# Three attentions: the value products of two neighbouring query tiles as one product of 256 columns

### What does this kernel compute?

```python
# 1. causal with a decay ("fox"): 16 heads, 1024 keys, 8 query blocks
s = einsum('bhqd,bhkd->bhqk', qi, kt) + fqi[..., None] - fk[:, :, None, :]
s = where(kpos[None, :] <= qpos[:, None], s, -inf)
o = einsum('bhqk,bhkd->bhqd', softmax(s), vt)
...
# 2. window: 8 heads, own block and its two neighbours, and 256 context keys, with a sink;
#    two further query blocks see the context keys alone
p = softmax(concat([where(mask, q @ k.T * scale, NEG_INF), sink]))[..., :-1]
...
# 3. dense ("mla"): 8 heads, 8 query blocks, 1280 keys, score width 96
o = softmax(q @ k_all.T * scale) @ v_all
```

### Which lines change?

Two neighbouring query tiles (steps s-1 and s) get their transposed probabilities side by side in `t_buf`, and the value products of both are issued together, in every second round of TensorE's loop. Key blocks that both tiles have are one matmul of 256 moving columns; the others stay matmuls of 128 columns behind them. In the window attention the shared blocks come first in the list. The turning, the placing, the scores and the spread stay in their rounds.

```diff
--- before.py
+++ after.py
@@ -1795,7 +1795,7 @@
         G = goff[s] + g
         n = len(steps[s].groups[g])
         eng.wait_ge(tr[r], G + 1)
-        to = t_buf[:, :, g, 0:n * P].rearrange("p e (n r q) -> p e n r q", r=2, q=P // 2)[:, :, :, r]
+        to = t_buf[:, :, 4 * g:4 * g + n, s % 2, r * (P // 2):(r + 1) * (P // 2)]
         of = cr.bank[4 + r].rearrange("p (e n q) -> p e n q", e=2, q=P // 2)[:, :, 0:n]
         copy(to, of).then_inc(te[r], 1)
 
@@ -1879,20 +1879,25 @@
                                             start=True, stop=True, skip_group_check=True)
                 last.then_inc(pv, 1)
 
-            def values(G):
-
-                s = step_of[G]
-                s_, g = steps[s], G - goff[s]
-                if g == 0 and s % 2 == 0 and s >= 4:
+            def values(s):
+
+                if s >= 5:
                     pe.wait_ge(ev, s // 2 - 1)
-                o = o_bank(s)[:, s % 2 * P:(s % 2 + 1) * P]
-                for n, blk in enumerate(s_.groups[g]):
+                two = steps[s - 1:s + 1]
+                common = [n for n in range(len(two[0].pv)) if n < len(two[1].pv) and two[0].pv[n][2] == two[1].pv[n][2]]
+                alone = [(n, i) for i in range(2) for n in range(len(common), len(two[i].pv))]
+                o = o_bank(s)
+                for g in range(len(two[1].groups)):
+                    pe.wait_ge(te[0], goff[s] + g + 1)
+                    pe.wait_ge(te[1], goff[s] + g + 1)
+                    for n in [n for n in common if n // 4 == g]:
+                        for h in range(2):
+                            nc.tensor.matmul(o[h * HD:(h + 1) * HD, 0:2 * P], two[1].pv[n][1](h), t_buf[:, h, n].rearrange("p i q -> p (i q)"),
+                                             start=(n == 0), stop=(n == len(common) - 1), skip_group_check=True)
+                for n, i in alone:
                     for h in range(2):
-                        if n == 0:
-                            pe.wait_ge(te[h], G + 1)
-                            pe.wait_ge(te[1 - h], G + 1)
-                        nc.tensor.matmul(o[h * HD:(h + 1) * HD], s_.pv[blk][1](h), t_buf[:, h, g, n * P:(n + 1) * P],
-                                         start=(blk == 0), stop=(blk == len(s_.pv) - 1), skip_group_check=True)
+                        nc.tensor.matmul(o[h * HD:(h + 1) * HD, i * P:(i + 1) * P], two[i].pv[n][1](h), t_buf[:, h, n, i],
+                                         start=False, stop=True, skip_group_check=True)
 
             for s in range(NS + 3):
                 np_ = len(steps[s].pieces) if s < NS else 0
@@ -1912,8 +1917,8 @@
                         turn(goff[s - 2] + 1)
                 if s >= 3:
                     spread(s - 3)
-                for g in range(ng):
-                    values(goff[s - 2] + g)
+                if ng and s % 2:
+                    values(s - 2)
 
         @block.scalar
         def _(act):
@@ -2043,7 +2048,7 @@
 def block_fox(cr):
     OT = cr.at(A_OT, KT, SEQ)
     qa, ka, vb, zb, nf = fox_home(cr)
-    s_buf, t_buf = cr.at(20480, 3, 2, SEQ), cr.at(8192, 2, 2, 512)
+    s_buf, t_buf = cr.at(20480, 3, 2, SEQ), cr.at(6144, 2, NT, 2, P)
     own_b, r_buf = cr.at(34816, 3, 2, P), cr.at(35584, 2, 2 * P)
 
     steps = []
@@ -2062,7 +2067,7 @@
                     terms.append((i * P, z, lambda h, n=n: own_b[:, n % 3, h], True))
                 pieces.append(Piece(a, z, lambda h, a=a, z=z, b=b: [ka[HD * h:HD * h + HD, b, a:z]], terms))
             steps.append(Step(p, lambda h, b=b, i=i: [qa[HD * h:HD * h + HD, b, i * P:(i + 1) * P]], pieces,
-                              [(j * P, lambda h, b=b, j=j: vb[:, b, j, HD * h:HD * h + HD]) for j in range(i + 1)],
+                              [(j * P, lambda h, b=b, j=j: vb[:, b, j, HD * h:HD * h + HD], j) for j in range(i + 1)],
                               OT[:, p, i // 2 * 2 * P:(i // 2 + 1) * 2 * P]))
 
     def own(s):
@@ -2945,24 +2950,25 @@
     nc = cr.nc
     OT = cr.at(A_H, 4, NTOK)
     qa, ka, vb, band, sinks = window_home(cr)
-    s_buf, t_buf, r_buf = cr.at(30720, 3, 2, 640), cr.at(34560, 2, 2, 512), cr.at(36608, 2, 2 * P)
+    s_buf, t_buf, r_buf = cr.at(30720, 3, 2, 640), cr.at(25600, 2, 5, 2, P), cr.at(36608, 2, 2 * P)
     g = HW_ // 2
     late = first_x(cr, cr.dram("x_rows", [NTOK, D]))
     steps = []
     for p in range(g):
         for i in range(NTC):
-            pieces, pv, w = [], [], 0
+            pieces, near, w = [], [], 0
             if i < NT:
                 b0, b1 = max(i - 1, 0), min(i + 1, NT - 1) + 1
                 w, lo = (b1 - b0) * P, (b0 - i + 1) * P
                 pieces.append(Piece(0, w, lambda h, b0=b0, b1=b1: [ka[HD * h:HD * h + HD, b0 * P:b1 * P]],
                                     [(0, w, lambda h, lo=lo, w=w: band[:, lo:lo + w], False)]))
-                pv += [((b - b0) * P, b) for b in range(b0, b1)]
+                near = [((b - b0) * P, b) for b in range(b0, b1)]
             pieces.append(Piece(w, w + CTX, lambda h: [ka[HD * h:HD * h + HD, SEQ:NTOK]],
                                 [(w, w + CTX, lambda h: band[:, 3 * P:5 * P], False)]))
-            pv += [(w, NT), (w + P, NT + 1)]
+            shared = [c for c in near if c[1] // 2 == i // 2]
+            pv = shared + [(w, NT), (w + P, NT + 1)] + [c for c in near if c not in shared]
             steps.append(Step(p, lambda h, p=p, i=i: [qa[HD * h:HD * h + HD, p % 2, i * P:(i + 1) * P]], pieces,
-                              [(c, lambda h, b=b: vb[:, b, HD * h:HD * h + HD]) for c, b in pv],
+                              [(c, lambda h, b=b: vb[:, b, HD * h:HD * h + HD], b) for c, b in pv],
                               OT[:, p, i // 2 * 2 * P:(i // 2 + 1) * 2 * P]))
 
     def sink(s, h):
@@ -4199,7 +4205,7 @@
     t_d = cr.dram("c_T", [512, NTOK])
     OT = cr.at(A_OT, KT, SEQ)
     qa, ka, vb = mla_home(cr)
-    s_buf, t_buf, r_buf = cr.at(24320, 3, 2, NTOK), cr.at(7168, 2, 3, 512), cr.small[:, 380:892].rearrange("p (n q) -> p n q", n=2)
+    s_buf, t_buf, r_buf = cr.at(24320, 3, 2, NTOK), cr.at(5120, 2, NTC, 2, P), cr.small[:, 380:892].rearrange("p (n q) -> p n q", n=2)
     none = cr.small[:, 892:893]
     late = [(OT[:, 4:KT], t_d.rearrange("(k p) n -> p k n", p=P)[:, :, 0:SEQ]),
             *first_x(cr, cr.dram("x_rows", [NTOK, D]))]
@@ -4211,7 +4217,7 @@
             for a, z in ((SEQ, NTOK), (0, SEQ // 2), (SEQ // 2, SEQ)):
                 pieces.append(Piece(a, z, lambda h, a=a, z=z, b=b: [ka[b][HD * h:HD * h + QKC // 2, j, a:z] for j in range(2)], [(a, z, lambda h, w=z - a: none.broadcast_to([P, w]), False)], True))
             steps.append(Step(p, lambda h, b=b, i=i: [qa[b][HD * h:HD * h + QKC // 2, j, i * P:(i + 1) * P] for j in range(2)], pieces,
-                              [(j * P, lambda h, b=b, j=j: vb[b][:, j, HD * h:HD * h + HD]) for j in range(NTC)],
+                              [(j * P, lambda h, b=b, j=j: vb[b][:, j, HD * h:HD * h + HD], j) for j in range(NTC)],
                               OT[:, p, i // 2 * 2 * P:(i // 2 + 1) * 2 * P]))
     attention(cr, "mla", steps, lambda p: mla_loads(cr, p), 1, late, s_buf, t_buf, r_buf, cr.at(37952, 384),
               prep=lambda ln: ln(nc.vector.memset(none, 0.0)), stored_by="oup")
```

### What did one profiled run look like?

The page is one execution under the profiler, slowest core; times in us unless marked ns, Lnnn a source line. Parts: engine busy times, 40 slices in busy tenths (PEclk is TensorE's granted clock), DMA queues, the critical chain, the costliest instruction groups (busy, mean ns, idle before and its releaser), DMA issues. The chain is left out here.

```text
span 4462.5 us, 74337 instructions
## 1 busy us (share of the span) xinstructions
PE 4110.1 (92%) x30096; PEld 2628.8 (59%) x30096; DVE 2364.5 (53%) x4884; ACT 1132.6 (25%) x2569; POOL 230.0 (5%) x281
## 2 busy tenths in 40 slices
PE   7996899999899999996999999989989995999997
PEld 4443756888667788674555445558757773333332
DVE  6408334433676554746555555534435556666664
ACT  2011222212575323832200001021135632000001
POOL 0100000000121000000000000000000000000000
PEclk9998999999999999997999999999999997999998
DMA  7658221132421112116567767740161114888986
GB/s 292 242 89 344 76 76 39 67 107 94 164 91 67 74 61 97 33 58 267 226 248 272 281 256 279 269 155 21 60 209 43 21 59 166 323 341 326 344 332 224
DMA packets 133594, 757.41 MB, mean 170 GB/s; under 512 B 14336, under 2 KB 52992, under 8 KB 97904
## 3 DMA queue, kind: packets, MB, share of 16 engines
q1 hardware_dynamic: 108048, 670.05, 40.1%
q0 software_dynamic: 20272, 64.76, 5.3%
q10 hardware_dynamic: 5040, 19.37, 1.2%
HBM read 663.46 MB, written 91.19 MB: 169 GB/s over the span
## 5 line engine op out<-in xcount | busy, mean ns | idle before, releaser
L440 PE MATMUL psum<-w_ring,arena 128*128 128x256 f32 (+1 forms) x2784 | 610.7, 378 | 19.8 <-PEq L199 8.5
L440 PEld LDWEIGHTS psum<-w_ring,arena 128*128 128x128 f32 x2784 | 522.8, 192 | 91.1 <-issue 21.2
L3362 PE MATMUL psum<-arena 128*64 128x512 f32 x2048 | 452.5, 593 | 2.6
L3392 PE MATMUL psum<-arena 128*128 128x512 f32 x1024 | 447.9, 595 | 3.7 <-DVE arena L3659 0.9
L440 PE MATMUL psum<-arena,w_ring 128*128 128x256 f32 x1600 | 352.9, 380 | 6.4 <-DVE arena L495 3.5
L3362 PE MATMUL psum<-w_ring,arena 128*64 128x512 f32 x1536 | 343.8, 597 | 2.8 <-issue 2.8
L3392 PEld LDWEIGHTS psum<-arena 128*128 128x128 f32 x1024 | 191.9, 190 | 237.6 <-issue 231.2
L440 PEld LDWEIGHTS psum<-arena,w_ring 128*128 128x128 f32 x1600 | 301.8, 190 | 49.5 <-DVE w_ring L536 3.6
L3362 PEld LDWEIGHTS psum<-arena 128*64 128x64 f32 x2048 | 150.8, 137 | 273.1 <-issue 271.0
L3510 ACT ACTIVATE arena<-psum 128x512 f32<-128x512 f32 x128 | 76.6, 598 | 911.6 <-PE psum L3362 911.6
L1851 PE MATMUL psum<-arena 48*128 48x512 f32 (+5 forms) x1440 | 292.1, 516 | 8.9 <-PEq L1464 3.5
(11 more groups left out here) (429 smaller groups left out, 5376.9 us busy)
## 6 DMA issues: line engine op xcount, KB each, us to landing
w_ring<-in_wstream SPq DMA_DIRECT2D x162, 2048.0 KB, 10.3
arena<-in_wstream SPq DMA_DIRECT2D x97, 2048.0 KB, 7.8
x_rows<-arena SPq DMA_DIRECT2D x26, 512.0 KB, 2.7
w_ring<-in_wstream ACTq DMA_DIRECT2D x6, 2048.0 KB, 7.8
arena<-x_rows SPq DMA_DIRECT2D x18, 512.0 KB, 7.3
xn_rows<-arena POOLq DMA_DIRECT2D x18, 512.0 KB, 7.3
arena<-f_rows SPq DMA_DIRECT2D x8, 1024.0 KB, 7.6
arena<-x_rows SPq DMA_DIRECT2D x8, 1024.0 KB, 9.1
```

Source lines behind the costliest of these rows:

```text
L440: last = self.cr.nc.tensor.matmul(out, l, r, start=(start and k == 0), stop=(k == len(pairs) - 1), skip_group_check=True)
L3362: last = nc.tensor.matmul(cr.bank[bank][HT * h:HT * (h + 1), :], left[:, k], right[:, 4 * h + k, :], start=(start and k == 0), stop=(k == ...
L3392: last = nc.tensor.matmul(cr.bank[YB[h]][:, :], hid[:, k], W[4 + h][:, k, :], start=(k == 4), stop=(k == 3))
```

### How fast was the old version?

| what | value |
|---|---|
| time, median of 3 runs | 4492.06 us (4484.34 to 4494.48) |
| span of the profiled execution | 4462.5 us |
| TensorE (PE) busy | 4110.1 us, 92% |
| VectorE (DVE) busy | 2364.5 us, 53% |
| ScalarE (ACT) busy | 1132.6 us, 25% |
| value products (L1894), PE busy | 207.2 us in 3104 instructions |
| turning (L1870), PE busy | 156.5 us in 3104 instructions |
| scores (L1851), PE busy | 292.1 us in 1440 instructions |
| mean granted TensorE clock | 0.969 |

### What was predicted before the run?

The prediction took TensorE, bound by columns, as the limit in all three attentions. Losses of 8, 10 and 10 us, about 28, less 5 for run-outs and 7 for hidden waits, gave 16 us more: 4508 us, range 4480 to 4532.

### Faster or slower?

The edit cost 1.2% of the run time.

The changed kernel takes 4544.91 us, the median of four runs (4541.98 to 4547.61), against 4490.11 us for the kernel before: a ratio of 1.0121 with a 95% interval of 1.0107 to 1.0134. It is 54.8 us slower. The forecast was 4508 us with a range of 4480 to 4532.

What follows compares the result with a forecast made beforehand.

Steps and rivals of the forecast that it cites:

- Fewer, wider products save next to nothing: TensorE's value products: bound by columns, 110 ns for 256 against 2 x 53; at most some 5 us of saved run-outs.
- The place of the products is what moves the time, and the even round cannot shrink by what it loses: TensorE's even rounds lose their value products and it waits at the turning; the mla odd round grows by 2.1 us.
- It put 8 us there: Mla attention: TensorE reaches the turning about half a microsecond before the probabilities; 0.5 us for 16 pairs, 8 us.
- Window attention, 10 us: Window attention, where ScalarE is busy 41.12 of 50 us: a loss of 0.5 us for 20 pairs, 10 us.
- Fox attention, "0.3 us for 32 pairs, 10 us": Fox attention's even round: the 0.64 us wait for VectorE's placing loses its cover; 0.3 us for 32 pairs, 10 us.
- less 5 for run-outs and 7 for hidden waits: Credits over the three attentions: 5 us for saved instruction run-outs, 7 us for waits hidden by the long odd bursts.
- gross loss: Sum of the losses estimated for the mla, window and fox attentions before credits: about 28 us.

### Why was the prediction wrong?

The main cause of the 54.8 us is the order of ScalarE's queue around the long burst of value products. The change takes the products out of every even round of TensorE's loop (a round takes in one step, a query tile for a pair of heads) and puts those of two steps together into the odd round. During that burst (4.49 us in the mla attention) ScalarE could make the exponentials of the next step, whose scores and maxima are ready; but in its queue they stand behind a placing (the copy of transposed probabilities out of PSUM) that needs the turning (TensorE's transposing of the probabilities) after the burst. So ScalarE idles, 4.25 us in one mla round, starts its exponentials in the even round, which no longer has products to hide them, and TensorE waits at the following turning. With the exponentials put ahead of the placing in the even rounds, and nothing else changed, the kernel took 4492.89 us, 1.0005 (0.9995 to 1.0014) of the kernel before: 52 of the 54.8 us came back. The Trainium skill, "TensorE: Matmul & The Clock Gate", section on the architectural detail of the array, says that the queues of ScalarE and VectorE are strictly first in, first out, while TensorE's can pull weight loads ahead; the traces here agree for ScalarE, since the exponentials stood behind a placing for which it sat idle 4.25 us, and ran inside the burst once they stood ahead of it.

- **Fewer, wider products save next to nothing: right.** The prediction said that TensorE is bound by columns, 53 ns for 128 and about 110 for 256. With the products back at 128 columns in the new place the kernel took 4543.31 us, against 4544.91 with 256.
- **The place of the products is what moves the time, and the even round cannot shrink by what it loses: right.** In the mla attention it foresaw TensorE arriving half a microsecond ahead of the exponentials; the trace has a wait of 0.52 us, and a pair of rounds 0.68 us longer. It put 8 us there; the waits for exponentials are 8.8 us. The attention grew by 12.8, as TensorE's busy time rose by 4.1 us too, in part because its last rounds ran at half clock.
- **Window attention, 10 us: right in size, 9.4 measured, but by luck.** The reason given was a busy ScalarE. TensorE's idle time before the turning rose by 17.7 us there, from 7.0 to 24.7, of which 11.7 ended on placings by VectorE and 10.7 on exponentials; 3.3 us less idle time before the products and 5.1 us less busy time brought the sum down to 9.4.
- **Fox attention, "0.3 us for 32 pairs, 10 us": the step that failed.** It measured 26.4 us, 0.8 a pair. The term priced one wait, that for VectorE's placing, and put two things at nothing: the exponentials and the clock, which was read as full. TensorE's waits for exponentials before the turning rose from 4.3 to 15.3 us. And in one round of six of the eight head pairs an idle time of about 1.5 us was followed by 3.4 us at half clock, which made eight score matmuls take 3.65 us where about 2 is usual; filling that idle time with useless products made the attention 9.8 us shorter, so the clock's part is about 10 of the 26 us. The wait that was priced rose from 9.6 to about 22.5 us, if eight idle times of about 1.47 us, for which the profile names no releaser, are counted to it: in those looked at, VectorE's placing ends 0.1 us before TensorE goes on.
- **The credits, "less 5 for run-outs and 7 for hidden waits": real, but taken from a gross loss that was too small.** The idle time before the value products fell by 11.3 us, from 17.1 to 5.8, and with the queue reordered TensorE's busy time is 8.2 us smaller in the fox and 5.6 in the window attention than before. But the idle time before the turning rose by 56.7 us, from 22.8 to 79.5, not by 28. Less 11.3, and with 3.2 us of longer busy time, that is the 48.6 us by which the three attentions grew.

So the direction was right, and so was the half of the mechanism that lies on TensorE: it comes too early in the round without products. The prediction did not see that ScalarE is late because it idles through the burst, and its gross loss was half of what was measured, 28 against 56.7 us. It was estimated per round from what one wait in one round would be, while the new waits end on whatever stands last behind the turning. That this end moves was seen in the runs too: with the exponentials of both kernels cut to 128 columns the pairing still cost 7.7 us in the fox and 8.4 in the window attention, and with the placings cut as well 12.1 and 14 us, because the kernel before gained more from that second cut. With the queue reordered TensorE still sat idle 48.6 us before the turning, nearly all of it for ScalarE's placings.

Left open: about 6 of the 54.8 us lie outside the attentions, and the reordered queue was not tried on the kernel before, so a gain that it would bring there too is not excluded. The trace of that kernel leaves little room for one: its turning waits for exponentials 4.3 us in the fox, 2.9 in the window and none in the mla attention, where the reordering gave the changed kernel back 52.

### What carries over to other kernels?

Work that is taken out of one round of a software pipeline and put into the next leaves a round without cover: ask not only what it costs where it arrives, but which other engine's work it was hiding where it left. Before two rounds' work is joined on one engine, reorder the other engines' queues so that what is ready before the long round stands ahead of what needs its end; here that one order was worth 52 us, and brought the kernel back to its old time, not below it. More columns per matmul is no gain where the trace shows that a run of matmuls already costs its columns.

### What did the runs show of the hardware?

TensorE's granted clock fell to its lower level (1.2 of 2.4 GHz) after short idle times in a stretch that was busy otherwise. Windows of the changed kernel around one such place in the fox attention, and of the last rounds of the mla attention, all engines, with the granted clock third from the end:

```profile
1260.00:1265.00 5.00, 3.70 (x40) 2.07 (x36) 4.86 (x24) 3.35 (x9) 0.78 (x2) 1.00 0.90 287
1265.90:1269.50 3.60, 3.60 (x20) 1.66 (x16) 2.59 (x9) 2.11 (x4) 2.10 (x3) 0.53 0.92 373
...
3658.70:3668.90 10.20, 6.57 (x60) 4.60 (x62) 1.24 (x4) 4.94 (x10) 0.00 (x0) 0.50 0.01 2
```

TensorE was busy 3.70 of the 5 us before and idle for 1.47 us at one piece, and then ran 3.4 us at half clock; this came at the same step of six head pairs, 34 us apart, and twice elsewhere. In the first two head pairs the same idle time, 1.45 and 1.47 us, was followed by no fall. The kernel before ran through the same steps at full clock, its longest piece of idle time there being 0.9 us. With useless products put into the idle time ahead of those six, they were gone, and the fox scores took 83.0 in place of 92.2 us. In the window and mla attentions of the changed kernel the waits of TensorE were at most 1.1 and 1.3 us, and but for the first and last rounds no such stretch appeared. In the last rounds of the mla attention TensorE was busy 6.57 of 10.20 us, at half clock; the kernel before stayed at full clock there, and the reordered kernel, whose mla attention is still 2.5 us longer than before, did not.
